# Sorted query tiles and a regrouped key copy for the dilated heads of a hybrid decoder step

## The edit

1. `rope` writes the prompt columns of group 1's and group 2's queries not in the order of tokens but sorted by tile: for group 2 the column of token 8q+j goes to 128j+q; for group 1 that of token 512n+8q+4a+r goes to 256r+128n+64a+q. The product with the cosines goes to a new tile `product` in SBUF and the add, which was in place, reads it and writes the sorted place. The add is cut where the sorted ranges end: one more instruction for the last chunk of each of the two slots (the 64 sample columns) and one more for the second chunk of group 1.
2. ScalarE makes a copy `k8` of the head's 1024 key columns, sorted by token modulo 8 (`keys_by_eight`), once a head in window 30, and counts it on a new semaphore. Before tile 8 of a head TensorE waits for it.
3. The score matmuls of groups 1 and 2 read 128 neighbouring query columns, and keys from `k8`: 128 neighbours for group 2, runs of 64 neighbours for group 1.
4. Within a tile of group 1 the rows are now in the order 64a+q instead of 2q+a. So there is a second mask `band4` with rows and columns in that order, and group 1's values are loaded, and its results stored, with four DMAs over 64 partitions each instead of two over 128.
5. The tables get two semaphores: `table_ready` for cosines and sines, on which VectorE waits before its first rotation, and `mask_ready` for the masks, on which it waits before the first mask. TensorE's wait for the tables is gone. `band4` (128 KB) is loaded between `band` and `pair`.

```diff
-    def by4(n0, n1, r):
-        return lambda x: x[:, 4 * P * n0 + r:4 * P * n1 - 3 + r:4]
+    def by4(nb, r):
+        return lambda x: x[:, 0:SEQ].rearrange("p (a r n q) -> p r n a q", a=2, r=4, n=2)[:, r, 0:nb + 1]
     def by8(j):
-        return lambda x: x[:, j:SEQ - 7 + j:8]
+        return lambda x: x[:, j * P:(j + 1) * P]
...
-            out.append((1, 4 * nb + r, by4(nb, nb + 1, r), by4(0, nb + 1, r), [4 * k + r for k in range(nb + 1)]))
+            t = 2 * r + nb
+            out.append((1, 4 * nb + r, plain(t, t + 1), by4(nb, r), [4 * k + r for k in range(nb + 1)]))
...
+def quarters(x, n, c0, c1):
+    return x[:, 0:SEQ].rearrange("p (r n a q) -> p n q a r", r=4, n=2, a=2)[:, n, (c0 - n * 512) // 8:(c1 - n * 512) // 8]
+def eighths(x, c0, c1):
+    return x[:, 0:SEQ].rearrange("p (j q) -> p q j", j=8)[:, c0 // 8:c1 // 8, :]
...
-                    by4 = v.rearrange("(n p r) c -> n p r c", n=2, r=4)
+                    by4 = v.rearrange("(n q a r) c -> n a q r c", n=2, a=2, r=4)
                     for n in range(2):
-                        sp.dma_start(vb[:, 1, 4 * n:4 * n + 4], by4[n]).then_inc(vb_ready[1], 16)
+                        for a in range(2):
+                            sp.dma_start(vb[a * 64:a * 64 + 64, 1, 4 * n:4 * n + 4], by4[n, a]).then_inc(vb_ready[1], 16)
...
-            for t, name in ((cos, "c_cos"), (sin, "c_sin"), (band, "c_band"), (pair, "c_pair")):
+            for t, name in ((cos, "c_cos"), (sin, "c_sin")):
                 sp.dma_start(t[:, :], A[name]).then_inc(table_ready, 16)
+            for t, name in ((band, "c_band"), (band4, "c_band4"), (pair, "c_pair")):
+                sp.dma_start(t[:, :], A[name]).then_inc(mask_ready, 16)
...
-                    mm = pe.matmul(out[:, 0:width(a)], rows(hT[:, e % 2, Q_SLOT + g, :]), keys(kT), start=True, stop=True)
+                    if a == QT:
+                        pe.wait_ge(k8_ok, e + 1)
+                    mm = pe.matmul(out[:, 0:width(a)], rows(hT[:, e % 2, Q_SLOT + g, :]), keys(kT if g == 0 else k8),
+                                   start=True, stop=True)
...
-            pe.wait_ge(table_ready, 16 * 5)
...
+            def keys_by_eight(h):
+                act.wait_ge(rope_ok, h * SLOTS * NC + NC)
+                after(act, sc_ok, h * NSTEP)
+                act.activation(k8[:, :].rearrange("p (j q) -> p q j", j=8),
+                               hT[:, h % 2, K_SLOT, 0:SEQ].rearrange("p (q j) -> p q j", j=8), ACT.Copy).then_inc(k8_ok, 1)
...
+                    if h < HEADS and w == NSTEP + 4:
+                        keys_by_eight(h)
...
-            dve.wait_ge(table_ready, 16 * 5)
+            dve.wait_ge(table_ready, 16 * 2)
...
-                dve.tensor_tensor(dst, bank[:, 0:cn], cos[:, c0:c0 + cn], ALU.mult)
+                to = dst if s <= Q_SLOT else product[:, 0:cn]
+                dve.tensor_tensor(to, bank[:, 0:cn], cos[:, c0:c0 + cn], ALU.mult)
...
+                if s <= Q_SLOT:
                     dve.tensor_tensor(dst, dst, half[:, 0:cn], ALU.add).then_inc(rope_ok, 1)
+                else:
+                    c1 = min(c0 + cn, SEQ)
+                    if s == Q_SLOT + 1:
+                        for n4 in range(2):
+                            a0, a1 = max(c0, n4 * 512), min(c1, n4 * 512 + 512)
+                            if a0 < a1:
+                                add = dve.tensor_tensor(
+                                    quarters(hT[:, h % 2, s], n4, a0, a1),
+                                    to[:, a0 - c0:a1 - c0].rearrange("p (q a r) -> p q a r", a=2, r=4),
+                                    half[:, a0 - c0:a1 - c0].rearrange("p (q a r) -> p q a r", a=2, r=4), ALU.add)
+                    else:
+                        add = dve.tensor_tensor(eighths(hT[:, h % 2, s], c0, c1), ...)
+                    if n == NC - 1:
+                        add = dve.tensor_tensor(dst[:, c1 - c0:], to[:, c1 - c0:], half[:, c1 - c0:cn], ALU.add)
+                    add.then_inc(rope_ok, 1)
...
-                    add = pair[:, :] if g == 2 else band[:, 2 * P - w:]
+                    add = pair[:, :] if g == 2 else (band, band4)[g][:, 2 * P - w:]
+                    if e == 0 and a == 0:
+                        dve.wait_ge(mask_ready, 16 * 4)
```

More of the change, by code:

```diff
@@ L1491, in stage_heads @@
     (proj_ok, part_ok, rope_ok, q_ok, blank, k_stored, sc_ok, masked, exp_ok, pt_ps, pt_ok, pv_ok, ev_ok, passed, table_ready,
-     kc_ready, vc_ready) = (
+     mask_ready, kc_ready, vc_ready, k8_ok) = (
         S("hd_" + n) for n in ("product", "rope_part", "rope", "sample_q", "blank", "k_stored", "scores", "masked", "exp",
-                               "p_transposed", "pt", "weighted", "evicted", "passed", "tables", "cache_k", "cache_v"))
+                               "p_transposed", "pt", "weighted", "evicted", "passed", "tables", "masks", "cache_k", "cache_v", "k_by_eight"))
     o_stored = [S(f"hd_o_stored{g}") for g in range(GROUPS + 1)]
@@ L1497, in stage_heads @@
     flat_h = G.h[:, :, :].rearrange("p t d -> p (t d)")
-    assert 2 * SLOTS * NTOK <= TILES * D
+    assert 2 * SLOTS * NTOK + 384 <= TILES * D
     hT = flat_h[:, 0:2 * SLOTS * NTOK].rearrange("p (u s n) -> p u s n", u=2, s=SLOTS)
-    cos, sin, band, pair, smask = H.cos, H.sin, H.band, H.pair, H.smask
+    product = flat_h[:, 2 * SLOTS * NTOK:2 * SLOTS * NTOK + 384]
+    cos, sin, band, band4, pair, smask = H.cos, H.sin, H.band, H.band4, H.pair, H.smask
+    k8 = c.sb("k8", [P, SEQ])
     half = c.sb("half", [P, 384])
@@ L1564, in rows_out @@
                 elif g == 1:
[L1565 removed]
+                    by4 = og.rearrange("(n q a r) c -> n a q r c", n=2, a=2, r=4)
                     for n in range(2):
[L1567 removed]
+                        for a in range(2):
+                            sp.dma_start(by4[n, a], ob[a * 64:a * 64 + 64, 1, 4 * n:4 * n + 4]).then_inc(o_stored[1], 16)
                 else:
                     sp.dma_start(og.rearrange("(n j) c -> n j c", j=8), ob[:, 2]).then_inc(o_stored[2], 16)
[L1571 removed]
+            for t, name in ((cos, "c_cos"), (sin, "c_sin")):
                 sp.dma_start(t[:, :], A[name]).then_inc(table_ready, 16)
[L1573 removed]
+            for t, name in ((band, "c_band"), (band4, "c_band4"), (pair, "c_pair")):
+                sp.dma_start(t[:, :], A[name]).then_inc(mask_ready, 16)
+            sp.dma_start(smask[:, :, :], A["c_smp"]).then_inc(mask_ready, 16)
             for g in range(GROUPS):
@@ L1604, in _ @@
             for g in range(GROUPS + 1):
-                sp.wait_ge(o_stored[g], (16, 32, 16, 32)[g] * HEADS)
+                sp.wait_ge(o_stored[g], (16, 64, 16, 32)[g] * HEADS)
         @block.gpsimd
@@ L1773, in rope @@
                 dve.wait_ge(part_ok, x + 1)
-                dve.tensor_tensor(dst, dst, half[:, 0:cn], ALU.add).then_inc(rope_ok, 1)
+                if s <= Q_SLOT:
+                    dve.tensor_tensor(dst, dst, half[:, 0:cn], ALU.add).then_inc(rope_ok, 1)
+                else:
[9 more added lines that the diff above has]
+                    else:
+                        add = dve.tensor_tensor(eighths(hT[:, h % 2, s], c0, c1),
+                                                to[:, 0:c1 - c0].rearrange("p (q j) -> p q j", j=8),
+                                                half[:, 0:c1 - c0].rearrange("p (q j) -> p q j", j=8), ALU.add)
+                    if n == NC - 1:
+                        add = dve.tensor_tensor(dst[:, c1 - c0:], to[:, c1 - c0:], half[:, c1 - c0:cn], ALU.add)
+                    add.then_inc(rope_ok, 1)
                 if s != K_SLOT and n == NC - 1:
@@ L1790, in mask @@
                 if t == 0:
-                    after(dve, o_stored[g], (16, 32, 16, 32)[g] * e)
+                    after(dve, o_stored[g], (16, 64, 16, 32)[g] * e)
                 dve.sem_inc(passed, 1)
@@ L1980, in layer_attention @@
     H.band = H.c.sb("band", [P, 2 * P])
+    H.band4 = H.c.sb("band4", [P, 2 * P])
     H.pair = H.c.sb("pair", [P, P])
@@ L2066, in _constants @@
     band = np.where((rel >= 0) & (rel <= WINDOW_KEYS), 0.0, NEG)
+    turn = 2 * (np.arange(P) % 64) + np.arange(P) // 64
+    band4 = band[turn][:, np.concatenate([turn, P + turn])]
     n = np.arange(P)
@@ L2089, in _constants @@
         "c_band": band.astype(f),
+        "c_band4": band4.astype(f),
         "c_pair": pair.astype(f),
```

2 lines of the change are left out of this document (1 added, 1 removed).

## The program it belongs to

```python
WINDOWS = (128, 512, 2048)
DILATIONS = (1, 4, 16)
...
def dilated_attention_prompt(q, k, v, dilation, window):
    span = window // dilation
    ...                     # query i sees keys i, i-d, i-2d, ..., i-window
    scores = jnp.einsum('brnqhc,brnkhc->brnhqk', qb, kc).astype(jnp.float32)
    ...
    lse = jax.nn.logsumexp(scores, axis=-1)
    p = jnp.exp(scores - lse[..., None])
    out = jnp.einsum('brnhqk,brnkhc->brnqhc', p.astype(v.dtype), vc)
...
k = rope(k, pos)
q = rope((xn @ attn_w_q[j]), pos) * (HEAD_DIM ** -0.5)
outs, lses = [], []
for g in range(N_ATTN_GROUPS):
    o, l = dilated_attention_prompt(q[:, :, g], k, v, DILATIONS[g], WINDOWS[g])
```

## The kernel as it stood

| | |
|---|---|
| three runs | 2629.4, 2635.62, 2638.54 us; median 2635.62 |
| the profiled execution | 2636.03 us; from its first to its last instruction (span) 2633.6 us |
| TensorE matmuls | busy 2317.9 us, 88% of the span |
| TensorE weight loads | busy 2021.2 us (they overlap the matmuls) |
| VectorE, ScalarE, GpSimd | busy 1321.9, 948.2 and 560.1 us |
| granted TensorE clock, mean | 0.922 of full speed |

### Profiler output for the unedited kernel

One profiled execution on the slowest core, in us unless ns is written; L12 is line 12 of the kernel. 1 busy time (PEld: TensorE's weight loads), 2 busy tenths in 40 slices (PEclk: granted clock), 3 DMA queues, 4 the chain that ended last, 5 costly groups with the idle time before them and its releaser, 6 DMA issues. The chain is left out here.

```text
span 2633.6 us, 35688 instructions
## 1 busy us (share of the span) xinstructions
PE 2317.9 (88%) x12124; PEld 2021.2 (77%) x12125; DVE 1321.9 (50%) x1825; ACT 948.2 (36%) x1421; POOL 560.1 (21%) x309
## 2 busy tenths in 40 slices
PE   5999978679999994898999999996786699999981
PEld 4999967658888883678999999995666588888870
DVE  4444342545558743505444444442855544657445
ACT  4111021225547642320433333344112244656442
POOL 3433120222122220202212222112002212222112
PEclk8999989579999997898999999998895799999995
DMA  3111020528578973614233433337315266688566
GB/s 142 51 45 48 24 85 19 208 92 306 217 295 322 362 235 125 215 42 140 69 110 104 110 114 109 104 84 233 135 46 201 83 236 255 249 301 313 222 221 219
DMA packets 212119, 427.29 MB, mean 162 GB/s; under 512 B 33984, under 2 KB 87104, under 8 KB 208448
## 3 DMA queue, kind: packets, MB, share of 16 engines
q1 hardware_dynamic: 191264, 351.62, 38.0%
q0 software_dynamic: 12992, 47.19, 5.4%
q10 hardware_dynamic: 7776, 27.34, 2.6%
HBM read 351.12 MB, written 85.48 MB: 166 GB/s over the span
## 5 line engine op out<-in xcount | busy, mean ns | idle before, releaser
L1629 PE MATMUL hd_pj<-lb_xh,la_wh 128*128 128x384 f32 (+1 forms) x768 | 271.0, 353 | 10.4 <-DMA hd_smask<-in_c_smp 10.4
L1053 DVE TENSOR_TENSOR raw_low_w<-raw_w,raw_high_w 128x2048 fp32r<-128x2048 f32 x120 | 270.4, 2295 | 18.3 <-ACT raw_high_w L992 13.7
L1629 PE MATMUL hd_pj<-lb_xh,la_wl 128*128 128x384 f32 (+1 forms) x768 | 253.0, 329 | 0.0
L1629 PE MATMUL hd_pj<-lb_xl,la_wh 128*128 128x384 f32 (+1 forms) x768 | 252.3, 328 | 0.0
L992 ACT ACTIVATE raw_high_w<-raw_w 128x2048 fp32r<-128x2048 f32 x120 | 223.1, 1912 | 5.5 <-DMA raw_w<-in_expert_w 5.4
L1053 DVE TENSOR_TENSOR e_wl_w<-raw_w,e_wh_w 128x2048 fp32r<-128x2048 f32 x64 | 145.5, 2315 | 154.3 <-ACT e_wh_w L992 154.3
L915 POOL COPY e_xg<-e_xn 128x1024 f32<-128x1024 f32 x52 | 81.9, 1574 | 651.2 <-PE e_tp L936 643.7
L334 PE MATMUL cv_pp<-lx_xh,lx_wh 128*128 128x384 f32 (+1 forms) x576 | 188.5, 327 | 3.3 <-POOLq L51 3.3
L334 PE MATMUL cv_pp<-lx_xl,lx_wh 128*128 128x384 f32 (+1 forms) x576 | 188.2, 327 | 0.0
L334 PE MATMUL cv_pp<-lx_xh,lx_wl 128*128 128x384 f32 (+1 forms) x576 | 188.2, 327 | 0.0
L929 PE MATMUL e_py<-e_wh_w,e_hh 128*128 128x512 f32 x416 | 170.7, 410 | 13.6 <-DVE e_hl L1067 8.9
(11 more groups left out here) (247 smaller groups left out, 5140.0 us busy)
## 6 DMA issues: line engine op xcount, KB each, us to landing
raw_w<-in_expert_w SPq DMA_DIRECT2D x96, 2048.0 KB, 10.9
s_ys<-e_ys ACTq DMA_DIRECT2D x52, 512.0 KB, 6.0
s_ys<-e_zero SPq DMA_DIRECT2D x32, 512.0 KB
la_wr<-in_w_heads SPq DMA_DIRECT2D x32, 512.0 KB, 6.3
mg_og<-s_og SPq DMA_DIRECT2D x24, 520.0 KB, 5.0
h<-in_conv_w_in_t SPq DMA_DIRECT2D x7, 1536.0 KB, 6.2
s_rows<-r_rows SPq DMA_DIRECT2D x18, 512.0 KB, 2.6
s_og<-hd_ob SPq DMA_DIRECT2D x16, 520.0 KB, 5.9
```

Source lines behind the costliest of these rows:

```text
L1053: op = dve.tensor_tensor(wl[m][:, k, :], raw[m][:, k, :], wh[m][:, k, :].bitcast(F32), ALU.subtract)
L1629: mm = pe.matmul(pj[x % 2][:, 0:cn], w[:, q % 2, k, :], v[:, k, c0:c0 + cn], start=(k == 0 and m == 0), stop=(k == DK - 1 and m == 2))
```

## Timing with the edit

Run time went down by 1.7%.

| | changed kernel | before, measured beside it |
|---|---|---|
| runs | 2587.16, 2590.55, 2590.75, 2597.09 us; median 2590.65 | median 2637.08 |
| ratio | 0.9827 [0.981, 0.9844] | |
| profiled execution | 2587.16 us, span 2584.9 | 2636.03 us, span 2633.6 |

Faster by 1.7%. The two profiled executions differ by 48.9 us. Measured a second time (e9), the changed kernel had a median of 2586.97 us over five runs against 2637.29, ratio 0.9815 [0.9802, 0.9829]. The profiled execution of 2587.16 us is the fastest of its four.

The account below looks back on a forecast made before the run. TensorE's own work was taken to bound a head's loop (busy 77.70 of 77.70 us). Scores 37.2, start 7.3, last head 2.1, less 0.7 for additions, sum to 45.9; 2636.0 - 45.9 = 2590 us, range 2580 to 2603.

Parts of the forecast that it names:

- Scores: Score matmuls of groups 1 and 2, heads 1 to 7: 5.3 us saved a head, 37.2 us in seven loops.
- Rival 2: Group 1's keys: runs of 64 stream no faster than spaced elements, 21.3 us of gain lost, total 2611; chance 0.04.
- Rival 4: Whole kernel: only the start's gain and little else, the period held by something unseen, 2625 to 2630; chance 0.03.
- Start: Block's start: TensorE begins without the table wait, then meets slot 2's weights; slot 2 starts 7.3 us earlier, bounds 5.3 to 8.3.
- Bounds 0 and 3; I take 0.9: Block's start: slot 2's weights land 0.9 us later, behind `band4` and two more DMAs for values; bounds 0 and 3.
- The rule on 64 partitions: Group 1's value loads: 64 partitions get no more bandwidth than 32, pushing slot 2's weights back 1 to 2 us more.
- Last head: Last head's loop without projection: ScalarE becomes the bound, 2.1 us saved (3.15 x 2/3), bounds 0 and 3.15.
- What is added: Key copy, extra adds, strided writes, semaphores and DMAs: 0.9 ns an element, nearly all hidden, 0.7 us lost; high end 7.
- the two short slacks: VectorE ahead of a head's first score (0.69 us) and tile 25's transposes (0.77 us): both shrink by 0.43 and hold.
- Rival 1: VectorE's scattered writes cost 2 to 4 ns an element; TensorE waits at two tight places, 3 to 10 us lost; chance 0.12.
- Rival 3: VectorE's scattered adds become TensorE's wait and the kernel gets slower; needs 5 ns an element, nearer 7; chance 0.03.

Follow-up runs that it names:

- e1: Changed kernel with only the keys sorted; queries stay in token order and results leave in the old order: 2610.03 us, ratio 0.9901.
- e2: Changed kernel with only the queries sorted; no key copy `k8`, keys read one element in 8: 2632.9 us, ratio 0.9976.
- e3: Kernel before with only the two table semaphores of part 5, no `band4`: 2632.11 us, ratio 0.9982.
- e4: Changed kernel with group 1's values loaded by two DMAs over 128 partitions again, so group 1's results are wrong: 2591.33 us, one run.
- e6: Changed kernel with one more scattered VectorE add, into an unread tile, in each of six rotations a head: 2594.69 us, one run.
- e5: Changed kernel with the weights of slots 2 and 3 loaded ahead of the values and the cache: 2587.72 us, one run.
- e8: Changed kernel with e5's load order, and ScalarE's first rounding of output weights in the last loop two windows later: 2585.28 us, ratio 0.9804.

## Afterwards

### Why the prediction was right

It said 2590.0 us; the median is 2590.65. The cause was right, and the terms were off in size in both directions, so that it came within 0.65 us is luck: the changed kernel's own runs lie between 2585.35 and 2597.09, and its second median is 3.7 lower.

- **Scores: right.** Every score costs what was said. The period fell by 5.64 us (77.67 to 72.03), not 5.3. Over seven heads the 16 scores save 5.37 us a head from start to start; the other 0.3 lies in the transposes right behind them, which the forecast left out: they take 0.02 us less behind a stream of neighbours (two are recorded with 0.38 us instead of 0.40). They are short in e1 too, and not in e2, so this goes with the keys. Rival 2 (runs of 64 no faster) is refuted by the 0.22 and 0.43 of group 1. Rival 4 is refuted by the loops' 38.6 us.
- **Start: right mechanism, mis-sized.** The stall did pass to slot 2's weights, but TensorE gained 5.45 us, not 7.3. The term that failed is "Bounds 0 and 3; I take 0.9" for the later landing: it was 2.6 (18.91 to 21.51). e3 and e4 split it: 0.7 with the semaphores alone, 0.6 with `band4`, 1.3 from the 64-partition loads. The first two are no larger than the 0.75 us by which the landing differs between executions with the same queue, so only the last is shown. The first part has a likely cause that no run isolates: SyncE sends head 0's keys (544 KB) out when their slot is done, before at 1212.62 behind the weights' landing, now at 1201.75 while they are under way. The forecast didn't follow that queue. The other 0.15 are a net: GpSimd's two scalings were 0.3 shorter; slot 2 of before starts at 1220.32, where the forecast took slot 1's end at 1220.58; and from slot 2's start to the first mask it is 28.8 us, before 28.6.
- **The rule on 64 partitions** (the Trainium skill, SBUF — State Buffer, Door 1: The DMA port swizzle). e4 measures 1.3 us for the 512 KB, inside the 1 to 2 us that the prediction worked out by it and then left out of its sum. The trace agrees. With that term the start would have come out at 5.3 to 6.3 us, and 5.45 were measured.
- **Last head: right.** 2.8 us were saved, where 2.1 were forecast as ScalarE's bound: nearer the whole 3.15 than two thirds of it, a factor for which no row spoke. ScalarE is at 93%, and of the waits of TensorE's weight loads in that stretch ten end with ScalarE's exponentials (waits in 1742 to 1785, changed kernel: engine, tile and line that wait, releaser: total us, count, longest):

```profile
PEld hd_ppt L1682 <- ACT hd_pr L1735: 4.7, 10, 0.7
```

- **What is added: right in price, and the losses small but larger than 0.7.** Scattered writes cost (0.85 - 0.56)/384 = 0.77 ns an element on VectorE and (2.07 - 1.06)/1024 = 1.0 on ScalarE, against the forecast 0.9. Five of seven periods are at 72.03 to 72.07, one is 0.68 above, so the two short slacks held where GpSimd stayed away, and e6 shows the same with 0.6 us more on VectorE. Seven loops are 2.0 us over seven times the floor, and those of before 1.1 over theirs. So catches and the last boundary took 0.9 more. Rival 1 had the right places (ahead of a tight TensorE step) and the right partner, GpSimd, but the price is 1 us, not 3 to 10. And neither it nor the forecast thought of the copy of the sample queries, which stands at the same places and is caught as well (e4, e5, e6). Rival 3 would have needed 5 ns an element.

The extra 0.33 us in each period (2.3 in seven loops), and 0.7 in the last head, made up for the 1.85 that the start fell short. That is why the sum for the block, 45.9, came close to 46.9. The remaining 2.0 of the profiled difference are the rest of the program, not the change.

### What to carry over

A matmul has two reads, and each pass costs at least the slower one: before you sort one operand, work out what the other will then cost, for the parts alone gave 18.0 and 1.2 us and together 38.6. Sorting belongs where the value is written anyway, on an engine with idle time, and is then nearly free. Before you blame the instruction that you made longer, look up which one was caught. When a wait for a table goes, follow the whole queue behind it to the next thing that is waited for; here the weights took over, and putting them first in the queue is worth the last 2.6 us of the start.

### What the runs showed of the hardware

- **TensorE, float32, from start to start.** Keys and queries both neighbouring: 0.11 us a pass of 128 columns, 0.215 of 256. Only the queries one in 4 or 8 (e1): 0.20 to 0.22, and 0.25 to 0.27. Only the keys, one in 8 (e2): 0.22 and 0.45. Both, one in 4 or 8 (before): 0.24 to 0.26, and 0.47. The spaced weight load alone is recorded with 326 ns against 188.
- **VectorE against GpSimd.** The adds, whose two inputs both lie in SBUF, took up to 2.62 us; all ten long ones of the changed kernel ran beside a GpSimd operation. Of the 96 cosine products, with one input in PSUM, 31 ran beside one, and none took over 0.559. The Trainium skill (SBUF — State Buffer, Who interferes with whom) says this of instructions with two SBUF inputs; the trace agrees. The copy of 64 sample columns, from SBUF to SBUF with one input, is caught too: 1.78, 1.85 and 1.92 us in e5 instead of 0.20. The loss moves with GpSimd's phase. That is how single executions (e4, e5) lost 3 us in loops that their edit doesn't touch.
- **DMA engines full at the start.** Their activity in 24 us from the block's first issue, changed kernel, then e4 (rows of 40 slices of 0.6 us). The engines are busy all along in both, but in the changed kernel the 15th to 19th slice move 148 to 225 GB/s, where e4 moves 289 to 323. That is after the four 64-partition loads are issued. By the 19th slice the changed kernel is 0.3 MB behind e4 and by the 23rd 0.5 MB, which is about 1.3 us at the 400 GB/s of the slices around it.

```profile
DMA  0396999999999999999999999999999999995210
GB/s 0 51 189 261 413 406 372 336 373 412 279 291 329 270 162 225 200 224 148 245 276 362 416 410 423 423 423 382 382 372 345 384 415 410 388 443 237 102 51 7
```

```profile
DMA  0397999999999999999999999999999999720000
GB/s 0 36 131 276 348 421 384 352 346 380 318 314 339 318 294 292 289 290 323 354 433 440 396 423 423 451 382 346 310 369 403 416 400 417 288 94 36 7 0 0
```

- **The granted clock after a short idle stretch.** In front of slot 2 TensorE stood idle for 2.49 us in the changed kernel and kept the full 2.4 GHz level, and so it did after 2.42 us in e9 and 2.02 in e1. After 2.69 us in e6 and only 1.95 in e2 the mean over the next slot was 0.79 and 0.87, so it spent part of it at the lower level, 1.2 GHz. The idle time alone doesn't decide it; what does is not shown. Where the clock falls, the next slot takes longer by about as much as the idle stretch itself (14.71 - 11.94 = 2.8 us in e6, 13.52 - 11.94 = 1.6 in e2), which is a reason to remove such a stretch as e5 and e8 do.
